# Retention's key block: 120 identity products on TensorE against 32 transposing DMAs

## Chip, cores and metric

The kernel runs on the 8 cores of one Trainium2 chip, each core on its own batch element, with no traffic between cores. The metric is the device time of the slowest core in microseconds.

## What is computed

A decoder block: a feed-forward layer, then two token mixers side by side (retention and differential attention), a gated merge, a second feed-forward layer and a final norm. The change lies in the retention. Per head (4 of them, key width 256, value width 512) the sequence of 2048 tokens is walked in 16 chunks of 128:

```python
def step(R, inp):
    qc, kc, vc = inp
    intra = jnp.einsum('bhcd,bhsd->bhcs', qc, kc) * decay_intra
    o = (jnp.einsum('bhcs,bhse->bhce', intra, vc)
         + jnp.einsum('bhcd,bhde->bhce', qc, R) * xi)
    R = R * g_chunk + jnp.einsum('bhsd,bhse->bhde', kc * zeta, vc)
    return R, o
```

The product with `R` wants the keys with the key width on the partitions; the update of `R` wants the same keys with the tokens on the partitions, so one of the two forms has to be transposed.

## The kernel before

Every engine runs a program written out by hand, in a fixed order, with semaphores between them. The stages are: load and transpose of x, first feed-forward layer, retention (`pe_ret`, `act_ret`, `dve_ret`, `pool_ret`, `sp_ret`), attention, merge, second feed-forward layer, output.

Retention runs over `q` = 0..63: head `q // 16`, chunk `n = q % 16`, block `b = q // 4` of four chunks (512 tokens). TensorE's order for one `q` is: the key-query product (`L919`, 2 matmuls into bank 2), the two identity products that transpose the chunk's keys into bank 6 (`L925`, none for `n` = 15), the three projections of chunk `q + 4` (`L891`, `L894`, 24 matmuls of 512 columns), the product with the values (`L936`), the product with the state (`L940`, none for `n` = 0), and the update product (`L947`, none for `n` = 15). A block's keys `r_kT` (two halves of the key width, `dq` = 0 and 1, each 128 x 512 bf16) are written by VectorE at `c` = 2 and 3 of the block before, while TensorE is four chunks ahead with the projections. ScalarE copies bank 6 into `r_k2` times `gam ** 128` (`L986`); the update product reads `r_k2`. VectorE updates the state `r_R32` (`L1040`), casts it to `r_Rbf` (`L1043`) and later forms the gated output `r_gtd` (`L1017`) of chunk `q - 3`.

SyncE's queue takes `r_gtd` chunk by chunk and transposes it by DMA into `r_gst` (`L1102`, 128 x 512 bf16). After the fourth chunk of a block it waits until all four have landed and stores the block (`L1106`). A second pair of `r_gst` tiles takes the next block. GpSimd loads the next head's weights when `q % 16` = 0, casting from float32 on the way: 1 MB for the gate (`pool_ret_gate`, `L836`, at heads 0 to 2) and 2 MB for queries, keys and values (`pool_ret_in`, `L823`, at heads 1 and 2); at head 3 it loads the first attention weights.

`R_UPD[q]` is the number of updates ahead of chunk `q`; `r_kv` counts update products; `r_wait_proj(eng, s, p)` waits until projection `p` has left its PSUM bank.

Of the kernel before, what the change touches and what calls it, by code (L numbers as in the profile page):

```python
# [8 lines left out]
AF = mybir.ActivationFunctionType  # L9
ALU = mybir.AluOpType  # L10
AX = mybir.AxisListType
F32, BF16 = dt.float32, dt.bfloat16
# [407 lines left out]
def pe_norm_pair(pe, t, s, i, m):  # L420

    tb, j = divmod(m, 4)
    if j == 0 and tb:
        pe.wait_ge(s.n_sd[i], tb)
    elif m == 0 and i == 1:
        pe.wait_ge(s.mod, 5)
    elif m == 0 and i == 2:
        pe.wait_ge(s.m_u, 32)
    pe.wait_ge(s.n_add[i], m + 1)
    pe.matmul(t.ps[7][:, :], lhsT=t.ones32[:, :], rhs=t.sq[2 * m % 4][:, :], start=j == 0,  # L430
              stop=j == 3).then_inc(s.n_mm[i], 1)
# [351 lines left out]
R_UPD = [sum(1 for x in RQ if x < q) for q in range(65)]  # L783
# [28 lines left out]
def r_wait_proj(eng, s, p):  # L812
    e, n = R_EVAC[p]
    eng.wait_ge(s.r_ea if e == "act" else s.r_ed, n)
# [84 lines left out]
def pe_ret(pe, t, s):  # L899
    pe.wait_ge(s.const_b, 32)  # L900
    pe_ret_proj(pe, t, s, 0, (0, 1))
    pe_norm_pair(pe, t, s, 1, 14)
    pe_norm_pair(pe, t, s, 1, 15)
    pe_ret_proj(pe, t, s, 0, (2,))
    for q in range(1, 4):
        pe_ret_proj(pe, t, s, q)
    for q in range(64):
        b, c = divmod(q, 4)
        bi, cs, n = b % 2, slice(c * 128, (c + 1) * 128), q % 16
        qT, kT, v = t.r_qT[bi], t.r_kT[bi], t.r_v[bi]  # L910
        if c == 0:
            r_wait_proj(pe, s, 3 * (q + 1))
            r_wait_proj(pe, s, 3 * (q + 3))
        if q == 0:
            r_wait_proj(pe, s, 5)
        if q >= 1:
            pe.wait_ge(s.r_PT, q)
        for dq in range(2):
            i = pe.matmul(t.ps[2][:, 0:128], lhsT=kT[:, dq, cs], rhs=qT[:, dq, cs], start=dq == 0, stop=dq == 1)  # L919
        i.then_inc(s.r_qk, 1)  # L920
        if n != 15:
            if R_UPD[q] >= 1:
                pe.wait_ge(s.r_k2, R_UPD[q])
            for dq in range(2):
                i = pe.transpose(out=t.psT6[:, dq * 128:(dq + 1) * 128], in_=kT[:, dq, cs], identity=t.idb[:, :])  # L925
            i.then_inc(s.r_kt, 1)
        if q + 4 < 64:
            pe_ret_proj(pe, t, s, q + 4)
        else:
            for i in range(3 * (q - 60), 3 * (q - 59)):  # L930
                pe_diff_proj(pe, t, s, 0, i)
        pe.wait_ge(s.r_PT, q + 1)
        if q >= 1:
            pe.wait_ge(s.r_osb, q)
        r_wait_proj(pe, s, 3 * q + 1)
        i = pe.matmul(t.ps[3][:, :], lhsT=t.r_PT[q % 2][:, :], rhs=v[:, c, :], start=True, stop=n == 0)  # L936
        if n > 0:
            pe.wait_ge(s.r_R, 4 * R_UPD[q])
            for dq in range(2):
                i = pe.matmul(t.ps[3][:, :], lhsT=qT[:, dq, cs], rhs=t.r_Rbf[:, dq, :], start=False, stop=dq == 1)  # L940
        i.then_inc(s.r_o, 1)
        if n != 15:
            pe.wait_ge(s.r_k2, R_UPD[q] + 1)
            if n == 0 and q:
                pe.wait_ge(s.r_R, 4 * R_UPD[q])
            for dq in range(2):
                i = pe.matmul(t.ps[4 + dq][:, :], lhsT=t.r_k2[R_UPD[q] % 2][:, dq * 128:(dq + 1) * 128], rhs=v[:, c, :],  # L947
                              start=True, stop=True)
            i.then_inc(s.r_kv, 1)

# [24 lines left out]
def act_ret(act, t, s):  # L975
    for q in range(4):
        act_ret_proj(act, t, s, q)
    for q in range(64):
        n = q % 16
        if n != 15:  # L980
            u = R_UPD[q]
            act.wait_ge(s.r_kt, u + 1)
            if u >= 2:
                act.wait_ge(s.r_kv, u - 1)
            gam = 1.0 - 2.0 ** (-5 - q // 16)
            act.activation(out=t.r_k2[u % 2][:, :], in_=t.psT6[:, 0:256], func=AF.Copy,  # L986
                           scale=float(gam ** 128)).then_inc(s.r_k2, 1)
        if q + 4 < 64:
            act_ret_proj(act, t, s, q + 4)
        if q >= 2:  # L990
            act_ret_e2(act, t, s, q - 2)
        act.wait_ge(s.r_o, q + 1)
        if q >= 2:
            act.wait_ge(s.r_bn, q - 1)
            act.wait_ge(s.r_nbf, q - 1)
        act.activation(out=t.r_osb[q % 2][:, :], in_=t.ps[3][:, :], func=AF.Identity,
                       scale=t.xi[:, q // 16:q // 16 + 1]).then_inc(s.r_osb, 1)
    act_ret_e2(act, t, s, 62)
    act_ret_e2(act, t, s, 63)
# [28 lines left out]
def dve_ret_state(dve, t, s, q):  # L1028
    h, n, u = q // 16, q % 16, R_UPD[q]
    gam = 1.0 - 2.0 ** (-5 - h)  # L1030
    if n == 15:
        return
    if n == 0:
        dve.wait_ge(s.r_zero, h + 1)
    else:
        dve.wait_ge(s.r_R, 4 * u)
    dve.wait_ge(s.r_kv, u + 1)
    dve.wait_ge(s.r_o, q + 1)
    for dq in range(2):
        dve.scalar_tensor_tensor(out=t.r_R32[:, dq, :], in0=t.r_R32[:, dq, :], scalar=float(gam ** 128),  # L1040
                                 in1=t.ps[4 + dq][:, :], op0=ALU.mult, op1=ALU.add).then_inc(s.r_R, 1)
        dve.wait_ge(s.r_R, 4 * u + 2 * dq + 1)
        dve.tensor_copy(out=t.r_Rbf[:, dq, :], in_=t.r_R32[:, dq, :]).then_inc(s.r_R, 1)  # L1043


def dve_ret_stats(dve, t, s, q):
# [44 lines left out]
        eng.wait_ge(s.r_tg[k], 16 * 32)  # L1091


def sp_ret(sp, d, t, s):
    for b in range(16):
        h, tb = divmod(b, 4)
        if b >= 2:
            sp.wait_ge(s.rsp[b % 2], 16 * (b // 2))
        for c in range(4):
            q = 4 * b + c  # L1100
            sp.wait_ge(s.r_gtd, q + 1)
            sp.dma_start_transpose(out=t.r_gst[b % 2][:, :, c * 128:(c + 1) * 128],  # L1102
                                   in_=t.r_gtd[q % 2][:, :]).then_inc(s.r_tg[q % 2], 16)
        for k in range(2):
            sp.wait_ge(s.r_tg[k], 16 * (2 * b + 2))
        sp.dma_start(out=d.ret_sp[tb, :, h * 4:(h + 1) * 4, :], in_=t.r_gst[b % 2][:, :, :]).then_inc(s.rsp[b % 2], 16)  # L1106
        if b == 14:
            sp.wait_ge(s.d_z, 3)
            sp_diff_ali(sp, d, t, s, 0)
# [322 lines left out]
def dve_diff(dve, t, s):  # L1432
    dve.wait_ge(s.neglam, 1)
    dve.wait_ge(s.sublnx, 1)
    dve.wait_ge(s.r_k2, 60)
    dve.memset(t.ps[6][:, 2 * ACC:3 * ACC], 1.0).then_inc(s.d_mset, 1)
    for p in range(8 * NS + 2):
        if p == 1:
            dve.wait_ge(s.d_z, 6)
        if p == 2:  # L1440
            dve.wait_ge(s.rsp[1], 16 * 8)
        for h, i, lo, hi in pieces_at(p, MID):
            if hi == 8:
                dve_diff_evac(dve, t, s, h, i)
        if epi_at(p - 2) is not None:
            dve_diff_epi2(dve, t, s, epi_at(p - 2))
            dve_diff_epi3(dve, t, s, epi_at(p - 2))
        if epi_at(p - 1) is not None:
            dve_diff_epi1(dve, t, s, epi_at(p - 1))
# [397 lines left out]
def memory(nc):  # L1847
    t = Bag()
# [34 lines left out]
    f = Arena(nc, A, top)  # L1883
# [18 lines left out]
    r = Arena(nc, A, C)  # L1902
# [3 lines left out]
    t.r_sg = [r(f"r_sg{k}", [128, 4, 512], BF16) for k in range(2)]  # L1906
    t.r_R32 = r("r_R32", [128, 2, 512], F32)
    t.r_Rbf = r("r_Rbf", [128, 2, 512], BF16)
    t.r_k2 = [r(f"r_k2{k}", [128, 256], BF16) for k in range(2)]
    t.r_PT = [r(f"r_PT{k}", [128, 128], BF16) for k in range(2)]  # L1910
    t.r_gtd = [r(f"r_gtd{k}", [128, 512], BF16) for k in range(2)]
    t.r_st = [r(f"r_st{k}", [128, 6], F32) for k in range(2)]
# [1 line left out]
    r = Arena(nc, N, top)  # L1914
    t.r_osb = [r(f"r_osb{k}", [128, 512], F32) for k in range(2)]
    t.r_nbf = [r(f"r_nbf{k}", [128, 512], BF16) for k in range(2)]
    t.r_gst = [r(f"r_gst{k}", [128, 4, 512], BF16) for k in range(2)]
    f = Arena(nc, A, C)
    t.d_dst = [f(f"d_dst{k}", [128, S], BF16) for k in range(2)]
    t.m_g0 = [f("m_g00", [128, 8, 512], BF16)]  # L1920
# [8 lines left out]
    f = Arena(nc, C, top)  # L1929
# [14 lines left out]
             for n in range(2)]  # L1944
    t.psum = nc.alloc_psum_tensor("psum", [128, 4096], F32)
    t.ps = [t.psum[:, i * 512:(i + 1) * 512] for i in range(8)]
    t.psT6 = t.ps[6][:, :].bitcast(BF16)
    t.psT7 = t.ps[7][:, :].bitcast(BF16)
    return t

# [1 line left out]
def semaphores(nc, es):  # L1952
    s = Bag()

    def one(name):
        return es.enter_context(nc.semaphore(name))
# [11 lines left out]
    s.n_sq, s.n_add, s.n_mm, s.n_sd, s.n_rs = ([one(f"{n}{i}") for i in range(4)] for n in ("n_sq", "n_add", "n_mm", "n_sd", "n_rs"))  # L1968
    s.nT, s.nA = ([one(f"{n}{i}") for i in range(4)] for n in ("nT", "nA"))
    s.f_pa, s.f_pb, s.f_po, s.f_silu, s.f_act, s.f_res = ({i: one(f"{n}{i}") for i in (0, 2)} for n in ("f_pa", "f_pb", "f_po", "f_silu", "f_act", "f_res"))  # L1970
    s.r_pj, s.r_ea, s.r_ed, s.r_qk, s.r_PT, s.r_kt, s.r_k2 = (one(n) for n in ("r_pj", "r_ea", "r_ed", "r_qk", "r_PT", "r_kt", "r_k2"))
    s.r_kv, s.r_R, s.r_o, s.r_osb, s.r_bn, s.r_ag, s.r_var = (one(n) for n in ("r_kv", "r_R", "r_o", "r_osb", "r_bn", "r_ag", "r_var"))
    s.r_pow, s.r_nm, s.r_nbf, s.r_gtd, s.r_zero = (one(n) for n in ("r_pow", "r_nm", "r_nbf", "r_gtd", "r_zero"))
    s.d_z, s.d_mset, s.d_pj, s.d_ev, s.d_sc, s.d_exp, s.d_pv = (one(n) for n in ("d_z", "d_mset", "d_pj", "d_ev", "d_sc", "d_exp", "d_pv"))
# [112 lines left out]
```

## Time and profile before

| | |
|---|---|
| median of 3 runs | 2370.6 us (2370.59 to 2370.62) |
| time of the profiled execution | 2371.32 us |
| its span on the slowest core (core 3) | 2369.8 us; the other cores 2361.6 to 2369.0 us |
| granted TensorE clock, mean of the cores | 0.974 (core 3) to 0.981 |
| busy | TensorE 95%, VectorE 42%, ScalarE 35%, GpSimd 14% |
| retention, as TensorE sees it | from about 596 us to 1013 us |

The span lies 0.8 us under the median and 1.5 us under the profiled execution's own time. Busy time of TensorE counts every matmul with its pipeline tail, so the distance between the starts of matmuls tells what one costs, and not its duration.

### The profile page before, as it was taken

The page shows a single profiled execution, that of the slowest core. Times are in us where ns is not written, and L with a number is a line of the kernel's source. Part 1 is how long each engine was busy: PE and PEld are TensorE (multiplying, and loading weights), DVE is VectorE, ACT ScalarE, POOL GpSimd, SP SyncE. Part 2 cuts the span into 40 slices and gives each one's busy share as a digit, 9 for nine tenths or more (in the row PEclk, how much of TensorE's full clock was granted, in tenths as well). Part 3 has the DMA queues.
Part 4 walks back from the last instruction along what each step waited for, and adds up shares of the span by engine and source line. Part 5 has one row for each costly group of instructions (what it writes and reads, how often), then busy time and mean ns, then how long its engine had stood idle before and what let it go on. Part 6 is the DMA issues. An engine that isn't in the chain of part 4 may idle for free.

```text
span 2369.8 us, 38360 instructions; the slowest of 8 cores (2361.6 to 2369.8 us)
## 1 busy us (share of the span) xinstructions
PE 2250.6 (95%) x13632; PEld 1109.6 (47%) x13632; DVE 1005.2 (42%) x1714; ACT 823.6 (35%) x1183; POOL 332.3 (14%) x337
## 2 busy tenths in 40 slices
PE   4899999998999999989999999899999999999986
PEld 3444444443444444445556565344444444444433
DVE  3423142446566666643343333222237342245255
ACT  4410101135444444346567776111115301110222
POOL 1100000122011111222223323000012000000011
PEclk6899999999999999999999999999999999999988
DMA  9855543741025523212222214988750224231002
GB/s 225 117 83 78 72 67 59 107 54 18 21 46 85 85 56 52 50 56 34 33 33 33 38 29 65 232 198 210 213 143 9 40 33 71 36 54 19 1 28 115
DMA packets 183655, 177.59 MB, mean 75 GB/s; under 512 B 81512, under 2 KB 162408, under 8 KB 178864
## 3 DMA queue, kind: packets, MB, share of 16 engines
q0 software_dynamic: 111088, 85.01, 26.8%
q1 hardware_dynamic: 72384, 90.13, 12.9%
q8 instruction: 116, 1.90, 0.3%
q14 instruction: 67, 0.55, 0.1%
HBM read 226.56 MB, written 20.97 MB: 104 GB/s over the span
## 4 chain that ended last, share of the span: by engine, by line
PE 87%; DVE 5%; DMA 3%; issue 2%; POOL 1%; ACT 1%; DVEq 0%; POOLq 0%; SPq 0%; ACTq 0%
PE psum L587 13%; PE psum L559 12%; PE psum L565 12%; PE psum L894 9%; PE psum L1322 5%; PE psum L1529 5%; PE psum L891 4%; PE psum L1516 4%; PE psum L1265 4%; PE psum L1292 3%; PE psum L1269 2%; PE psum L1545 2%; PE psum L1580 2%; DMA xs<-x 2%; PE psum L430 1%
## 5 line engine op out<-in xcount | busy, mean ns | idle before, releaser
L559 PE MATMUL psum<-hT,wA 128*128 128x512 bf16 x1408 | 334.1, 380 | 6.6 <-DVE hT L253 3.3
L617 ACT ACTIVATE sa<-psum 128x512 bf16<-128x512 f32 x176 | 104.7, 596 | 671.3 <-PE psum L559 671.3
L565 PE MATMUL psum<-hT,wA 128*128 128x512 bf16 x1408 | 332.6, 379 | 0.0
L627 DVE TENSOR_TENSOR actb<-psum,sa 128x512 bf16<-128x512 f32 x176 | 121.4, 691 | 475.9 <-PE psum L565 465.6
L587 PE MATMUL psum<-actb,wB 128*128 128x512 bf16 x1408 | 321.1, 388 | 2.0 <-DVE actb L627 2.0
L636 DVE SCALAR_TENSOR_TENSOR xT<-psum,gatef,xT 128x512 f32<-128x512 f32 x256 | 191.8, 750 | 128.1 <-PE psum L587 114.2
L587 PEld LDWEIGHTS psum<-actb,wB 128*128 128x128 bf16 x1408 | 139.9, 100 | 180.7 <-issue 27.7
L1379 ACT ACTIVATE d_P<-psum,abias 128x1024 bf16<-128x1024 f32 x200 | 194.2, 986 | 73.2 <-PE psum L1307 37.2
L559 PEld LDWEIGHTS psum<-hT,wA 128*128 128x128 bf16 x1408 | 136.9, 98 | 172.0 <-issue 10.3
L565 PEld LDWEIGHTS psum<-hT,wA 128*128 128x128 bf16 x1408 | 137.8, 98 | 166.4 <-issue 0.5
L1322 PE MATMUL psum<-d_V,d_P 128*128 128x129 bf16 x2176 | 178.0, 222 | 4.3 <-DVE d_oall L1407 4.1
L1322 PEld LDWEIGHTS psum<-d_V,d_P 128*128 128x128 bf16 x2176 | 136.4, 98 | 59.5 <-issue 41.5
L1265 PE MATMUL psum<-hT,wB 128*128 128x512 bf16 x512 | 143.2, 384 | 2.7 <-DVE d_Q L1395 1.7
L1379 ACT ACTIVATE d_P<-psum 128x1024 bf16<-128x1024 f32 (+1 forms) x120 | 106.9, 896 | 73.9 <-PE psum L1296 41.2
L1040 DVE SCALAR_TENSOR_TENSOR r_R<-r_R,psum 128x512 f32<-128x512 f32 x120 | 82.0, 683 | 111.5 <-PE psum L947 111.5
L894 PE MATMUL psum<-wA,hT 128*128 128x512 bf16 x512 | 122.6, 383 | 4.2 <-ACT r_v L959 4.2
L1529 PE MATMUL psum<-m_g,wA 128*128 128x512 bf16 x512 | 114.6, 382 | 10.6 <-DMA m_g<-ret_sp 10.6
L1292 PE MATMUL psum<-d_Q,d_K 64*128 64x512 bf16 (+3 forms) x640 | 115.2, 356 | 6.8 <-ACT d_P L1379 3.7
L891 PE MATMUL psum<-hT,wA 128*128 128x512 bf16 x512 | 121.0, 379 | 0.0
L1595 ACT ACTIVATE m_s<-psum 128x512 f32<-128x512 f32 x64 | 38.1, 597 | 237.5 <-DVE m_y L1631 185.0
L1621 DVE TENSOR_TENSOR m_s<-psum,m_s 128x512 f32<-128x512 f32 x32 | 22.1, 692 | 194.7 <-PE psum L1529 194.7
L861 POOL TENSOR_TENSOR r_mv<-r_mv,nhalf 128x1 f32<-128x1 f32 x64 | 47.3, 739 | 380.7 <-DVE r_mv L1055 380.7
(151 smaller groups left out, 2664.3 us busy)
## 6 DMA issues: line engine op xcount, KB each, us to landing
m_g<-ret_sp SPq DMA_DIRECT2D x32, 1024.0 KB, 5.5
wA<-w_ffn_in POOLq DMA_DIRECT2D x20, 1024.0 KB, 15.9
wC<-w_cond POOLq DMA_DIRECT2D x14, 1024.0 KB, 9.2
wB<-w_ffn_out POOLq DMA_DIRECT2D x10, 1024.0 KB, 15.1
m_din<-diff_sp SPq DMA_DIRECT2D x12, 768.0 KB, 8.1
xs<-x SPq DMA_DIRECT2D x16, 512.0 KB, 11.5
ret_sp<-r_gst SPq DMA_DIRECT2D x16, 512.0 KB, 2.7
out<-ost SPq DMA_DIRECT2D x16, 512.0 KB, 2.7
```

The costliest lines, as they stand in the source:

```text
L559: a = pe.matmul(pa[:, :], lhsT=wa[:, kc, ft * 128:(ft + 1) * 128], rhs=t.hT[:, kc, tsl(tb)], start=kc == 0, stop=kc == KC - 1)
L565: b = pe.matmul(pb[:, :], lhsT=wb[:, kc, ft * 128:(ft + 1) * 128], rhs=t.hT[:, kc, tsl(tb)], start=kc == 0, stop=kc == KC - 1)
L587: o = pe.matmul(po[:, :], lhsT=wo[:, ft, dc * 128:(dc + 1) * 128], rhs=t.actb[q % 2][:, ft, tsl(tb)], start=(q, ft) == terms[0], stop=(q, ...
L627: dve.tensor_tensor(out=t.actb[c % 2][:, ft, tsl(tb)], in0=t.ps[2 + n % 2][:, :], in1=t.sa[n % 2][:, :], op=ALU.mult).then_inc(s.f_act[i], 1)
L636: dve.scalar_tensor_tensor(out=t.xT[:, dc, tsl(tb)], in0=t.ps[OUT_BANK[m]][:, :], scalar=t.gatef[:, i * 8 + dc:i * 8 + dc + 1], in1=t.xT[: ...
L891: i = pe.matmul(r_bank(t, p)[:, :], lhsT=w[:, kc, cc * 128:(cc + 1) * 128], rhs=t.hT[:, kc, tsl(tb)], start=kc == 0, stop=kc == KC - 1)
L894: i = pe.matmul(r_bank(t, p)[:, :], lhsT=t.hT[:, kc, tok], rhs=(wv if part == 1 else wg)[:, kc, :], start=kc == 0, stop=kc == KC - 1)
L1265: m = pe.matmul(bank[:, :], lhsT=w[:, kc, :], rhs=t.hT[:, kc, tsl(tb)], start=kc == 0, stop=kc == KC - 1)
L1292: i = pe.matmul(banks[m][:, off:512], lhsT=t.d_K[k][half[m], kk], rhs=t.d_Q[k][half[m], q], start=True, stop=j < 0 and h >= N_EXT)
L1322: i = pe.matmul(acc(t, slot, 129), lhsT=t.d_P[g % 4][:, m, j * 128:(j + 1) * 128], rhs=t.d_V[qkv_set(h)][:, kt, 0:129], start=kt == 0 and ...
L1379: act.activation(out=t.d_P[g % 4][:, :, off:512], in_=t.psum[:, 1024 * (g % 2):1024 * (g % 2 + 1)].rearrange("p (m c) -> p m c", m=2)[:, : ...
L1529: i = pe.matmul(t.ps[4 + yc][:, :], lhsT=wro[:, half * 8 + kc, yc * 128:(yc + 1) * 128], rhs=src[:, kc, :], start=half == 0 and kc == 0, s ...
```

## The change

The two identity products of a chunk and ScalarE's copy of their result go away, with semaphores `r_kt` and `r_k2` and the tile pair `r_k2`. Instead SyncE transposes each half of a block's keys straight from `r_kT` with one DMA (128 x 512 bf16) into `r_k[dq]`. There is one pair of tiles `r_k`, one for each half and none for a second block, so the transposes of block `b` wait until the last update product of block `b - 1` (`r_kv`). They stand in SyncE's queue behind the first `r_gtd` transpose of block `b - 1`, ahead of the second. The update product waits for them (`r_kd`). The factor `gam ** 128` moves from the keys into VectorE's cast of the state.

```diff
 def pe_ret(pe, t, s):
-        if n != 15:
-            if R_UPD[q] >= 1:
-                pe.wait_ge(s.r_k2, R_UPD[q])
-            for dq in range(2):
-                i = pe.transpose(out=t.psT6[:, dq * 128:(dq + 1) * 128], in_=kT[:, dq, cs], identity=t.idb[:, :])
-            i.then_inc(s.r_kt, 1)
...
         if n != 15:
-            pe.wait_ge(s.r_k2, R_UPD[q] + 1)
+            pe.wait_ge(s.r_kd, 32 * (b + 1))
             if n == 0 and q:
                 pe.wait_ge(s.r_R, 4 * R_UPD[q])
             for dq in range(2):
-                i = pe.matmul(t.ps[4 + dq][:, :], lhsT=t.r_k2[R_UPD[q] % 2][:, dq * 128:(dq + 1) * 128], rhs=v[:, c, :],
+                i = pe.matmul(t.ps[4 + dq][:, :], lhsT=t.r_k[dq][:, c, :], rhs=v[:, c, :],
                               start=True, stop=True)
 def act_ret(act, t, s):
-        n = q % 16
-        if n != 15:
-            u = R_UPD[q]
-            act.wait_ge(s.r_kt, u + 1)
-            if u >= 2:
-                act.wait_ge(s.r_kv, u - 1)
-            gam = 1.0 - 2.0 ** (-5 - q // 16)
-            act.activation(out=t.r_k2[u % 2][:, :], in_=t.psT6[:, 0:256], func=AF.Copy,
-                           scale=float(gam ** 128)).then_inc(s.r_k2, 1)
 def dve_ret_state(dve, t, s, q):
-        dve.tensor_copy(out=t.r_Rbf[:, dq, :], in_=t.r_R32[:, dq, :]).then_inc(s.r_R, 1)
+        dve.tensor_scalar(out=t.r_Rbf[:, dq, :], in0=t.r_R32[:, dq, :], scalar1=float(gam ** 128), scalar2=None,
+                          op0=ALU.mult).then_inc(s.r_R, 1)
+def sp_ret_k(sp, t, s, b, dq):
+
+    if b >= 1:
+        sp.wait_ge(s.r_kv, R_UPD[4 * b])
+    r_wait_proj(sp, s, 3 * (4 * b + 2 + dq))
+    sp.dma_start_transpose(out=t.r_k[dq][:, :, :],
+                           in_=t.r_kT[b % 2][:, dq, :]).then_inc(s.r_kd, 16)
 def sp_ret(sp, d, t, s):
+    sp_ret_k(sp, t, s, 0, 0)
+    sp_ret_k(sp, t, s, 0, 1)
     for b in range(16):
         h, tb = divmod(b, 4)
         if b >= 2:
             sp.wait_ge(s.rsp[b % 2], 16 * (b // 2))
         for c in range(4):
             q = 4 * b + c
+            if b < 15 and c == 1:
+                sp_ret_k(sp, t, s, b + 1, 0)
+                sp_ret_k(sp, t, s, b + 1, 1)
             sp.wait_ge(s.r_gtd, q + 1)
```

The tiles `r_k` take the room of `r_k2` and 1 KB behind `r_gst`; nothing else moves. One wait on `r_k2` at the start of `dve_diff` goes away too.

## Rows read from the trace of the kernel before

**Rows 1.** The page: shares of the chain of work that ended last, by engine.

```profile
PE 87%; DVE 5%; DMA 3%; issue 2%; POOL 1%; ACT 1%; DVEq 0%; POOLq 0%; SPq 0%; ACTq 0%
```

**Rows 2.** Stretch of retention: length, PE, PEld, DVE, ACT, POOL busy, clock, DMA.

```profile
590.00:1010.00 420.00, 416.45 (x2179) 197.59 (x2177) 257.99 (x650) 194.08 (x337) 64.36 (x82) 1.00 0.31 56
```

**Rows 3.** TensorE in retention: the identity products, and all of its waits.

```profile
L925 PE MATMUL psum<-idb,r_kT 128*128 128x128 bf16 x120 | 16.5, 219 | 0.0
...
PE psum L1269 <- DVE d_Q L1395: 2.3, 2, 1.3
```

**Rows 4.** TensorE in order of time, end of chunk 19 and chunk 20: start, us, line.

```profile
724.54 0.59 PE L947 MATMUL psum<-r_v,r_k 128*128 128x512 bf16 x2
724.98 0.28 PE L919 MATMUL psum<-r_qT,r_kT 128*128 128x128 bf16 x2
725.09 0.28 PE L925 MATMUL psum<-idb,r_kT 128*128 128x128 bf16 x2
725.20 1.89 PE L891 MATMUL psum<-hT,wA 128*128 128x512 bf16 x8
...
731.03 0.59 PE L947 MATMUL psum<-r_v,r_k 128*128 128x512 bf16 x2
```

**Rows 5.** The same one head later, chunk 36.

```profile
833.83 0.59 PE L947 MATMUL psum<-r_v,r_k 128*128 128x512 bf16 x2
```

**Rows 6.** VectorE: the state's cast, and the nearest scaling of float32 from SBUF.

```profile
L1043 DVE CAST r_Rbf<-r_R x120: 426/427/1902, 603.6 to 1009.7; 128x512 bf16<-128x512 f32 x120
...
L253 DVE TENSOR_SCALAR hT<-xn,gs,modT 128x512 bf16<-128x512 f32 x10 | 4.6, 538 | 0.2 <-DVE gs L347 0.2
```

**Rows 7.** SyncE's queue in order of time (x4: from the first to the fourth).

```profile
698.81 19.69 SPq L1102 DMA_TRANSPOSE r_gst<-r_gtd  x4
...
726.65 18.13 SPq L1102 DMA_TRANSPOSE r_gst<-r_gtd  x4
...
776.04 20.59 SPq L1102 DMA_TRANSPOSE r_gst<-r_gtd  x4
...
828.59 18.65 SPq L1102 DMA_TRANSPOSE r_gst<-r_gtd  x4
```

**Rows 8.** SyncE's transposes: all, then landings of those of 717.3, 726.7, 729.7, 828.6, 832.5.

```profile
L1102 SPq DMA_TRANSPOSE r_gst<-r_gtd x64: 1173/1176/2078, 620.6 to 1022.3; - x64
...
DMA to landing us min/median/max: 2.4/2.4/9.1
...
DMA to landing us min/median/max: 8.8/8.8/8.8
...
DMA to landing us min/median/max: 6.9/6.9/6.9
...
DMA to landing us min/median/max: 4.2/4.2/4.2
...
DMA to landing us min/median/max: 7.2/7.2/7.2
...
DMA to landing us min/median/max: 3.8/3.8/3.8
```

**Rows 9.** GpSimd's loads issued after 704 us: issue, and the last one's landing.

```profile
705.34 2.63 POOL L823 DMA_DIRECT2D wA<-w_in  x3
...
wA<-w_in POOLq DMA_DIRECT2D x1, 1024.0 KB, 23.5
```

**Rows 10.** TensorE behind two earlier waits, and one stretch behind the first with its clock.

```profile
585.37 3.57 PE L894 MATMUL psum<-wA,hT 128*128 128x512 bf16 x8 [4.19 <-ACT r_v L959]
...
591.20 1.89 PE L891 MATMUL psum<-hT,wA 128*128 128x512 bf16 x8
...
1023.45 0.29 PE L1292 MATMUL psum<-d_Q,d_K 64*128 64x256 bf16 x2 [3.18 <-ACT d_P L1379]
...
1023.98 1.91 PE L1265 MATMUL psum<-hT,wB 128*128 128x512 bf16 x4
...
589.00:590.00 1.00, 1.00 (x3) 0.30 (x2) 0.00 (x0) 0.60 (x1) 0.00 (x0) 0.50 0.00 0
```

More of the change, by code:

```diff
@@ L1434, in dve_diff @@
     dve.wait_ge(s.sublnx, 1)
-    dve.wait_ge(s.r_k2, 60)
     dve.memset(t.ps[6][:, 2 * ACC:3 * ACC], 1.0).then_inc(s.d_mset, 1)
@@ L1908, in memory @@
     t.r_Rbf = r("r_Rbf", [128, 2, 512], BF16)
-    t.r_k2 = [r(f"r_k2{k}", [128, 256], BF16) for k in range(2)]
+    t.r_k = [r("r_k0", [128, 4, 128], BF16)]
     t.r_PT = [r(f"r_PT{k}", [128, 128], BF16) for k in range(2)]
@@ L1917, in memory @@
     t.r_gst = [r(f"r_gst{k}", [128, 4, 512], BF16) for k in range(2)]
+    t.r_k.append(r("r_k1", [128, 4, 128], BF16))
     f = Arena(nc, A, C)
@@ L1946, in memory @@
     t.ps = [t.psum[:, i * 512:(i + 1) * 512] for i in range(8)]
-    t.psT6 = t.ps[6][:, :].bitcast(BF16)
     t.psT7 = t.ps[7][:, :].bitcast(BF16)
@@ L1970, in semaphores @@
     s.f_pa, s.f_pb, s.f_po, s.f_silu, s.f_act, s.f_res = ({i: one(f"{n}{i}") for i in (0, 2)} for n in ("f_pa", "f_pb", "f_po", "f_silu", "f_act", "f_res"))
-    s.r_pj, s.r_ea, s.r_ed, s.r_qk, s.r_PT, s.r_kt, s.r_k2 = (one(n) for n in ("r_pj", "r_ea", "r_ed", "r_qk", "r_PT", "r_kt", "r_k2"))
+    s.r_pj, s.r_ea, s.r_ed, s.r_qk, s.r_PT = (one(n) for n in ("r_pj", "r_ea", "r_ed", "r_qk", "r_PT"))
+    s.r_kd = one("r_kd")
     s.r_kv, s.r_R, s.r_o, s.r_osb, s.r_bn, s.r_ag, s.r_var = (one(n) for n in ("r_kv", "r_R", "r_o", "r_osb", "r_bn", "r_ag", "r_var"))
```

## The prediction

> **What bounds the kernel now.** I read the page first, for the chain that ended last: TensorE holds 87% of it and DMA 3% [rows 1]. Then the table of busy times by stretch, because the change touches one stage only: from 590 to 1010 us TensorE is busy for 416.5 of 420 us at a granted clock of 1.00, that is 2.4 GHz, VectorE for 258 and ScalarE for 194, and the DMA engines for 0.31 of the stretch [rows 2]. Then TensorE's groups and waits inside retention: the only wait is 2.3 us at the very end, for VectorE, in attention's first projections [rows 3]. So retention runs at the pace of TensorE's instructions. What TensorE no longer does comes off the end, and each wait that it gets is added to it. Last I read SyncE's queue and the landings, since that is where the work goes.
>
> **What it takes off TensorE.** The 120 identity products are 60 pairs, one for each chunk but the last of a head. Their busy time of 16.5 us [rows 3] contains pipeline tails and is not their price. In order of time, the key-query pair starts at 724.98, the identity pair at 725.09, the projection at 725.20 [rows 4]: a pair costs 0.11 us, and the four small matmuls follow each other every 0.055 us, so the neighbours close up when two of them go. 60 x 0.11 = 6.6 us. The bounds: nothing, if the projection's first weights then became what it waits for (the same 0.055 us spacing in front of 512 columns speaks against that), and 60 x 2 x 0.219 = 26 us by the mean duration, which the starts exclude. I take 6.6.
>
> VectorE's page of the Trainium skill ("VectorE: DVE Perf Modes", The three transpose paths and the rules behind it) puts a 128 x 128 transpose at 390 ns on TensorE and 1309 ns by DMA, and advises TensorE where the result may lie in PSUM, which speaks against this change. By its 390 ns the products would be worth 120 x 0.39 = 47 us, by the row 6.6; the row decides, since these products stream behind one another.
>
> **Edits at nothing.** ScalarE's 60 copies lie on an engine busy for 46% of the stretch, and nothing waited for them in rows 3. The state's cast becomes a multiplication: 427 ns now; the nearest scaling of float32 from SBUF to bf16 took 538 ns, with two operands [rows 6]. Between 427 and 538 I take 427, since one constant is less than two operands. At 538 it is 0.22 us more in a chunk of 6.48 us, in which VectorE is idle for some 2.5 us; were that cover gone, 60 x 0.22 = 13 us.
>
> **What it adds: a deadline for SyncE.** There is one pair of tiles, so the transposes of a block start after the last update product of the block before, and must have landed at its own first one. A chunk takes 6.48 us: the update products of chunks 20 and 36 start at 731.03 and 833.83 [rows 4, 5], 16 chunks of which one has no state product (0.43) and one no update and no identity pair (0.54): (102.80 + 0.97) / 16 = 6.486.
>
> *A block without weight loads*, block 7. The first transpose of the outputs of block 6 is issued at 776.04 [rows 7] and keeps the queue for 1.18 us, to 777.2 [rows 8]. The update product of chunk 27 starts at 731.03 + 7 x 6.48 = 776.4, and ends, 0.59 later, at 777.0. So the two key transposes are issued at 777.2 and 778.4, and the second lands 2.4 us behind its issue [rows 8], at 780.8. It is wanted at 782.9, less some 0.3 for the load of weights and the saved pair: 1.8 us to spare. Block 4, the first of a head, is the tightest: its queue is free at 698.81 + 1.18 [rows 7], its second transpose lands at 703.6, and chunk 16 wants it at 731.03 - 4 x 6.48 - 0.3 = 704.8. 1.2 us to spare, and the loads of the next head come only behind it. These 13 blocks cost nothing. What is queued behind them in SyncE is the second transpose of outputs, which comes due some 4 us later in each chunk.
>
> *Blocks 5 and 9*, the second of heads 1 and 2, fall into the loads. GpSimd issues 3 MB after 704 us; the last megabyte, issued at about 707, lands 23.5 us later, near 730.6 [rows 9]. In that time the outputs' transposes land late: that of 717.3 after 8.8 us, at 726.1 [rows 8]. SyncE waits for it, as it wants to store block 3, and so the first transpose of block 4's outputs is issued only at 726.65 [rows 7], well behind update product 19, which is over at 725.1 [rows 4]. The key transposes of block 5 then follow at about 728.0 and 729.2. The two that stood around this place landed at 726.65 + 6.9 = 733.5 and 729.7 + 4.2 = 733.9 [rows 8], 0.4 us apart, behind the end of the load. With two more between them, at 0.4 each, the second key transpose lands at 734.3. Chunk 20 wants it at 731.03 - 0.2 for the weights, and, as TensorE has saved five pairs since it set off the loads, 0.55 earlier: 730.3. **TensorE idles for 4.0 us.** Bounds: landing 2.4 us after issue, at 731.6, idle 1.3; landing after 8.8 us, at 738.0, idle 7.7. I choose the rows of the same microseconds. One head later, the same: issues at 828.59 [rows 7] + 1.2 = 829.8 and 831.0; the neighbours landed at 828.59 + 7.2 = 835.8 and 832.5 + 3.8 = 836.3 [rows 8]; so 836.6, wanted at 833.83 - 0.2 - 0.55 = 833.1 [rows 5]. **Idle 3.5 us**, bounds 0.3 and 6.7. Head 3 loads only 0.75 MB, and heads' third blocks find the queues empty.
>
> On how two issuers share an engine, the Trainium skill ("DMA: Bandwidth & Descriptors", Queues, rings and completion order) says that an engine alternates between the rings by packet. By that rule a transpose would pass through the load at about half the rate; the 8.8 us against 2.4 us in the same load show a longer delay than a halved rate of a short transfer.
>
> *The clock.* Behind a wait of 4.19 us TensorE took 591.20 - 585.37 = 5.83 us for 16 matmuls that take 3.45 at full clock (8 every 1.73, rows 4), at a granted clock of 0.50, the 1.2 GHz level [rows 10]: 2.4 us lost. Behind one of 3.18 us four matmuls took 1.91 instead of 1.04, 0.9 us, and more may follow them. I take 2.0 for each of the two stalls, 4.0 in all; bounds 0 and 4.8.
>
> **Sum.** -6.6 + 4.0 + 3.5 + 4.0 = +4.9 us. Nothing downstream takes it in: attention, merge and the loads of the last stages are set off by TensorE's progress. Against the span: 2369.8 + 4.9 = 2374.7; against the profiled execution's own 2371.3, which lies 0.7 over the median: 2376.2; against the median of 2370.6: **2375.5 us**. A measurement of this kernel tells 0.2%, 4.7 us, from no change.
>
> **Rivals.**
> 1. *Both stalls, at full clock.* A stall near 3 us may leave the clock alone. -6.6 + 7.5 = +0.9: 2371.5. For it: I know only two gaps. Against: both lost time.
> 2. *Faster: the key transposes meet their deadline*, or nearly. The deciding point is a landing within 2.4 us of the issue for block 9 (then 0.3 idle), and a first issue 1.3 us earlier for block 5. Price: -6.6 + 0 to 1.6, so 2364.0 to 2365.6. For it: the load's last byte is near, and the slowest core may change. Against: four landings of 3.8 to 8.8 us just there.
> 3. *Every block waits.* If the scaling delays the outputs or two transposes in a row land later than 2.4 us, by over 1.2 us in block 4 or 1.8 in the others, each of the 13 further blocks waits. At 1 us each, 2375.5 + 13 = 2388.5. Against: the slack above.
> 4. *The identity pairs were hidden.* The projection then starts no earlier: no -6.6, but stalls 0.55 shorter each; 2370.6 + 6.4 + 4.0 = 2381.0. Against: the 0.055 us steps.
>
> **From this to the numbers.** The forecast case 0.42, its own range 2372.5 to 2379 (idle 2.5 to 5 in each block); rival 1, 0.22; rival 2, 0.18; rival 3, 0.09; rival 4, 0.09. The range runs from rival 2's 2364 to 2382, over rival 4, and leaves out rival 3 and the farthest bounds. Faster by over 0.2%: rival 2 and a little of rival 1, 0.20. Slower: 0.27 of the forecast case (above 2375.3), rivals 3 and 4: 0.45. Within: the rest, 0.35.
>
> **What the new profile would show.** The projection 0.11 us behind the key-query product instead of 0.22, in every chunk. TensorE waiting for the key transposes at the update product, twice, for 3 to 5 us, in chunks 20 and 36, and the granted clock at 0.50 behind both. A head of 16 chunks in 102.8 - 1.65 = 101.15 us where nothing stalls (heads 0 and 3). The cast at 0.43 us. Landings of 2.4 us in the 13 other blocks. The prediction is wrong if the waits stand at other chunks, if they are under 2 us, if the clock stays at 1.00 behind them, or if another core with earlier landings sets the time.

## The result and the profile after

The changed kernel takes 2379.2 us (median) against 2370.6 us of the kernel before; the ratio is 1.0032, 95% interval 1.0020 to 1.0044. It is slower by some 0.3%, 7.6 us by the ratio. In some executions of either kernel one die ran at a lower granted clock and took longer (two of the changed kernel's six, at 2421.3 and 2668.5 us); the ratios leave them out, and so do the medians of the table below, where the changed kernel has 2377.9 us. The forecast was 2375.5 us, in a range of 2364 to 2382. In the profiled execution core 0 is the slowest with a span of 2378.4 us; the eight spans run from 2361.6 to 2378.4 us, where before they lay between 2361.6 and 2369.8 us.

The whole change of the program lies in one stage, and there is a measure of that stage free of the rest: the time from the first to the last key-query product of a core, in the group of that line. The line of before, core 3, has 1006.3 - 596.4 = 409.9 us (all eight cores: 409.9 to 410.0); of after, core 0, it has 1017.2 - 595.2 = 422.0 us.

```profile
L919 PE MATMUL psum<-r_qT,r_kT x128: 219/219/219, 596.4 to 1006.3; 128*128 128x128 bf16 x128
```

```profile
L919 PE MATMUL psum<-r_qT,r_kT x128: 219/219/314, 595.2 to 1017.2; 128*128 128x128 bf16 x128
```

By core, 0 to 7, the changed kernel needs 422.0, 421.3, 412.0, 412.4, 413.0, 411.9, 416.1 and 414.7 us. So every core lost in this stage, by 2 to 12 us. That cores 2, 3 and 5 have shorter spans than before comes from the rest of the kernel, where the program is the same: span less stage is 1951.6 to 1959.9 us by core before, and 1949.6 to 1957.0 after. Next the waits of TensorE in that stage on core 0 (waited for, us in total, times, longest); the 2.3 us of before [rows 3] have a new companion of 11.4 us:

```profile
PE psum L941 <- DMA r_k<-r_kT: 11.4, 2, 6.1
PE psum L1269 <- DVE d_Q L1395: 1.4, 1, 1.4
PE psum L894 <- DVE r_kT L992: 0.5, 2, 0.3
```

The longest is in chunk 36, the other in chunk 20. TensorE of core 0 in order of time, which answers to [rows 4]:

```profile
727.84 0.59 PE L934 MATMUL psum<-r_Rbf,r_qT 128*128 128x512 bf16 x2
733.69 1.01 PE L941 MATMUL psum<-r_v,r_k 128*128 128x512 bf16 x2 [5.25 <-DMA r_k<-r_kT]
734.49 0.42 PE L919 MATMUL psum<-r_qT,r_kT 128*128 128x128 bf16 x2
734.71 3.62 PE L891 MATMUL psum<-hT,wA 128*128 128x512 bf16 x8
...
740.41 1.89 PE L894 MATMUL psum<-wB,hT 128*128 128x512 bf16 x8
...
743.22 0.28 PE L919 MATMUL psum<-r_qT,r_kT 128*128 128x128 bf16 x2
743.33 1.89 PE L891 MATMUL psum<-hT,wA 128*128 128x512 bf16 x8
...
844.29 1.01 PE L941 MATMUL psum<-r_v,r_k 128*128 128x512 bf16 x2 [6.12 <-DMA r_k<-r_kT]
```

Two things are to be seen. At 743.22 and 743.33 the projection follows the key-query product after 0.11 us, with nothing between. And behind the wait, update, key-query product and 16 projection matmuls take 740.41 - 733.69 = 6.7 us instead of 4.0. The stretch table says why (length, then the busy time of five engines with their instructions, and the granted clock in the seventh place): 0.50, the 1.2 GHz level.

```profile
735.00:738.00 3.00, 3.00 (x8) 1.06 (x7) 2.79 (x6) 0.00 (x0) 0.00 (x0) 0.50 0.00 0
```

SyncE's queue on core 0 shows where the key transposes stand (answers to [rows 7]), then the landings of the outputs' transposes of 818.1 and 824.5, and of the two key transposes of 839.3 and 840.6:

```profile
725.33 0.32 SPq L1106 DMA_DIRECT2D ret_sp<-r_gst  x1
725.80 1.27 SPq L1102 DMA_TRANSPOSE r_gst<-r_gtd  x1
727.22 2.54 SPq L1085 DMA_TRANSPOSE r_k<-r_kT  x2
...
836.41 0.32 SPq L1106 DMA_DIRECT2D ret_sp<-r_gst  x1
837.21 1.89 SPq L1102 DMA_TRANSPOSE r_gst<-r_gtd  x1
839.25 2.53 SPq L1085 DMA_TRANSPOSE r_k<-r_kT  x2
```

```profile
DMA to landing us min/median/max: 9.7/10.8/11.8
...
DMA to landing us min/median/max: 3.6/4.0/4.4
```

The last output transpose of block 7 lands 11.8 us after 824.5, at 836.3; SyncE waits for it, stores, sends the first output transpose of block 8 and only then the keys of block 9. The update product wanted the keys at 844.29 - 6.12 = 838.2, before the first of them was even issued. So in this stall the wait in the queue is the larger part, and the landing, 3.6 us after 840.6, the smaller. Core 1 shows it purely: its last output transpose of block 7 was issued at 822.5 and landed after 13.2 us, SyncE issued the keys only at 838.0 and 839.3, and these landed in 2.4 to 2.6 us, as in a quiet stretch:

```profile
DMA to landing us min/median/max: 13.2/13.2/13.2
...
835.80 0.32 SPq L1106 DMA_DIRECT2D ret_sp<-r_gst  x1
836.60 1.25 SPq L1102 DMA_TRANSPOSE r_gst<-r_gtd  x1
838.01 2.50 SPq L1085 DMA_TRANSPOSE r_k<-r_kT  x2
...
DMA to landing us min/median/max: 2.4/2.5/2.6
...
841.89 1.01 PE L941 MATMUL psum<-r_v,r_k 128*128 128x512 bf16 x2 [5.75 <-DMA r_k<-r_kT]
```

On all eight cores the last output transpose of block 3 landed after 8.4 to 11.9 us and that of block 7 after 8.3 to 13.2, but the key transposes of block 5 after 2.4 to 6.1 and those of block 9 after 2.4 to 4.4. What the load holds up is for the most part the outputs' transposes, and SyncE's wait for them holds up the keys.

### The profile page after: what moved, and what is told of

It is laid out like the page before. It is cut to its first block, busy times and chain, and to the rows that moved or that the text cites. A ratio compares the mean times of both kernels' runs of the same rounds, so it can differ in the third digit from the quotient of the medians.

```text
span 2378.4 us, 37757 instructions; the slowest of 8 cores (2361.6 to 2378.4 us)
## 1 busy us (share of the span) xinstructions
PE 2228.6 (94%) x13293; PEld 1098.3 (46%) x13512; DVE 1004.8 (42%) x1714; ACT 806.9 (34%) x1123; POOL 332.2 (14%) x337
## 4 chain that ended last, share of the span: by engine, by line
PE 84%; DVE 5%; DMA 4%; issue 3%; ACT 2%; POOL 1%; SPq 0%; DVEq 0%; POOLq 0%; ACTq 0%
PE psum L587 12%; PE psum L565 12%; PE psum L559 12%; PE psum L894 8%; PE psum L1322 5%; PE psum L1528 5%; PE psum L1515 4%; PE psum L1265 4%; PE psum L891 4%; PE psum L1292 3%; PE psum L1269 2%; PE psum L1544 2%; DMA xs<-x 2%; PE psum L1579 2%; PE psum L430 1%
## 5 line engine op out<-in xcount | busy, mean ns | idle before, releaser
L587 PE MATMUL psum<-actb,wB 128*128 128x512 bf16 x1377 | 315.2, 385 | 3.7 <-DVE actb L627 2.0
L1265 PE MATMUL psum<-hT,wB 128*128 128x512 bf16 x462 | 129.2, 382 | 4.4 <-DVE d_V L1390 1.3
L1528 PE MATMUL psum<-m_g,wA 128*128 128x512 bf16 x502 | 115.0, 384 | 11.8 <-DMA m_g<-ret_sp 11.1
## 6 DMA issues: line engine op xcount, KB each, us to landing
wC<-w_cond POOLq DMA_DIRECT2D x14, 1024.0 KB, 11.4
```

The costliest lines, as they stand in the source:

```text
L587: o = pe.matmul(po[:, :], lhsT=wo[:, ft, dc * 128:(dc + 1) * 128], rhs=t.actb[q % 2][:, ft, tsl(tb)], start=(q, ft) == terms[0], stop=(q, ...
L1265: m = pe.matmul(bank[:, :], lhsT=w[:, kc, :], rhs=t.hT[:, kc, tsl(tb)], start=kc == 0, stop=kc == KC - 1)
L1528: i = pe.matmul(t.ps[4 + yc][:, :], lhsT=wro[:, half * 8 + kc, yc * 128:(yc + 1) * 128], rhs=src[:, kc, :], start=half == 0 and kc == 0, s ...
```

## The experiments

| kernel | median us, without the longer executions | ratio to before (95%) | first to last key-query product, us |
|---|---|---|---|
| before | 2370.6 | | 409.9 to 410.0 |
| changed | 2377.9 | 1.0032 (1.0020 to 1.0044) | 411.9 to 422.0 |
| e1, loads cut | 2367.3 | 0.9984 (0.9974 to 0.9994) | 405.5 to 405.6 |
| e2, before with loads cut | 2371.3 | 1.0014 (0.9995 to 1.0032) | 409.9 to 410.0 |
| e3, no key transposes | 2365.8 | 0.9979 (0.9970 to 0.9988) | 405.5 to 405.6 |
| e4, stalls filled | 2375.5 | 1.0024 (1.0012 to 1.0035) | 412.4 to 418.3 |
| e5, e1 and key copy first | 2363.6 | 0.9969 (0.9958 to 0.9980) | 403.2 to 404.3 |
| e6, before, key copy first | 2369.7 | 0.9992 (0.9982 to 1.0001) | 409.2 to 409.3 |
| e7, second pair | 2391.1 | 1.0078 (1.0043 to 1.0113) | 410.5 to 421.8 |
| e8, second pair, early | 2374.8 | 1.0018 (1.0008 to 1.0028) | 405.5 to 418.4 |
| e9, load four chunks later | 2376.3 (one run) | | 409.6 to 419.7 |
| e10, e5 and e8 | 2362.8 | 0.9971 (0.9961 to 0.9982) | 403.2 to 403.3 |

The medians stand beside the kernel before on the same chips, at 2370.9 us (e1 to e4), 2370.8 (e5 to e8) and 2368.9 (e9 and e10). The stage, in the last column, is read from one execution of each kernel.

**e1, the loads of the next head cut up.** The last argument names the parts that are loaded: (0, 1) are the weights of queries and keys, (2,) those of values.

```diff
-            if 1 <= h < 3:
-                pool_ret_in(pool, d, t, s, h + 1)
...
+        if 1 <= h < 3 and q % 16 == 4:
+            pool_ret_in(pool, d, t, s, h + 1, (0, 1))
+        if 1 <= h < 3 and q % 16 == 8:
+            pool_ret_in(pool, d, t, s, h + 1, (2,))
```

> The changed kernel with the loads of queries', keys' and values' weights for the next head cut up: the gate's 1 MB where it was, 1 MB four chunks later, 1 MB eight chunks later, so that no load is under way when a block's key transposes are due. Theory (the stalls come from key transposes caught in the 3 MB load): no wait of TensorE for r_k at chunks 20 and 36, granted clock 1.00 through retention, 6.6 us under the kernel before: 2364. Rival 1 (the key transposes cost time by themselves, by traffic or by slower chunks, wherever they lie): stays near 2376 to 2379. Rival 2 (only part of the wait is the load's): waits of 1 to 2 us remain, 2366 to 2370.

No core waits for `r_k` any more, and the stage takes 405.5 us on all of them. The changed kernel is now faster than the one before, by 0.16%. So the stalls are the load's doing. The theory put it too narrowly, though: core 1 above has its stall with key transposes that landed in 2.4 us, so it is not only these that are caught in the load, but the outputs' transposes ahead of them. And the stage gains 4.4 us, and not the 6.6 of my theory.

**e2, the same cut in the kernel before.**

> The kernel before with the same cut of the loads. Theory: nothing in it waits for the loads or for what they delay, so 2370.6, a ratio of 1.000 within 0.1%. Rival (the loads already cost the kernel before something, so that the gain of the cut kernel is not the change's): faster by 1 us or more.

409.9 to 410.0 us, no change: the gain of e1 is the change's own. The ratio's interval holds 1.

**e3, the key transposes left out but for block 0.** All update products read the keys of block 0, so the state differs from the reference's.

```diff
-            if b < 15 and c == 1:
-                sp_ret_k(sp, t, s, b + 1, 0)
-                sp_ret_k(sp, t, s, b + 1, 1)
...
-            pe.wait_ge(s.r_kd, 32 * (b + 1))
+            pe.wait_ge(s.r_kd, 32)
```

> The changed kernel with the key transposes of block 0 alone; the update products of all blocks read the keys of block 0, so the state is another one. It shows what TensorE, ScalarE and VectorE gain without any deadline. Theory: 60 pairs at 0.11 us, 6.6 us under before, 2364.0, on every core. Rival (the pairs were hidden behind weight loads of TensorE): 2370.6. Rival (the pairs cost more than their starts show): under 2362.

Again 405.5 to 405.6 us, as in e1: 30 DMA transposes beside the work of the other engines cost nothing, as long as nobody waits for them. And 4.4 us is what the change can give at all in this order of the instructions. Where the other 2.2 us went, a chunk of e1 on core 0 shows, one in which VectorE copies keys out of PSUM:

```profile
617.24 0.59 PE L944 MATMUL psum<-r_v,r_k 128*128 128x512 bf16 x2
617.67 0.28 PE L922 MATMUL psum<-r_qT,r_kT 128*128 128x128 bf16 x2
...
619.51 1.89 PE L897 MATMUL psum<-wA,hT 128*128 128x512 bf16 x8
...
620.28 0.28 DVE L1057 TENSOR_TENSOR r_PT<-psum,m 128x128 bf16<-128x128 f32 x1
620.48 0.68 DVE L995 TENSOR_TENSOR r_kT<-psum,kdec 128x512 bf16<-128x512 f32 x1
...
621.31 1.89 PE L897 MATMUL psum<-wC,hT 128*128 128x512 bf16 x8
```

The third projection starts 1.80 us behind the second, 0.07 more than eight matmuls need (1.73). It writes the bank that the key copy empties, and the copy ends at 620.48 + 0.68 = 621.16, 0.15 ahead of that start. VectorE's chain of state updates begins with the update product and not with the projections. In the same chunk of the kernel before the copy ends at 616.01 + 0.68 = 616.69, 0.19 ahead of the projection at 616.88:

```profile
616.01 0.68 DVE L1007 TENSOR_TENSOR r_kT<-psum,kdec 128x512 bf16<-128x512 f32 x1
...
616.88 1.89 PE L894 MATMUL psum<-wC,hT 128*128 128x512 bf16 x8
```

If the projection can't start nearer than 0.15 behind the copy, the slack was 0.04 us. Without the identity pair the projections come 0.11 us nearer to VectorE's chain, and 0.04 of it is gained and 0.07 lost. The distances between the key-query products of the chunks, before against e1 on core 0, add up to what is measured: 30 chunks are shorter by the full 0.11 us, 24 with a key copy by 0.04 to 0.05, and six not at all (chunks 7 and 54, where the two waits of 0.3 us for `r_kT` lie in e1, and 59 to 62, of which the last three wait for VectorE's `d_Q`). That makes 4.4.

**e5, the key copy ahead of the masking,** with the cut loads of e1:

```diff
+        if q + 4 < 64 and q % 4 >= 2:
+            dve_ret_kT(dve, t, s, q + 4)
         dve.wait_ge(s.r_qk, q + 1)
...
-        if q + 4 < 64 and q % 4 >= 2:
-            dve_ret_kT(dve, t, s, q + 4)
```

> The changed kernel with the loads cut up as in the first experiment, and VectorE's copy of the keys out of PSUM put ahead of its masking of the key-query product. The trace of the cut kernel shows TensorE 0.07 us late at the third projection in the 30 chunks with a key copy, and 0.25 us at two more, because that copy frees the bank. Theory: those 2.5 us come back: every chunk takes 6.37 us, 6.6 us under the kernel before, 2364, and 2 to 3 us under the cut kernel. Rival (the 0.07 us come from something else, such as weight loads): the same 6.43 us in those chunks and 2367.

The stage takes 403.2 to 403.3 us on four cores, 6.7 under before and 2.3 under e1. The other four wait for key transposes once, for 0.2 to 0.9 us, for instance core 5 in chunk 32:

```profile
804.31 0.59 PE L944 MATMUL psum<-r_v,r_k 128*128 128x512 bf16 x2 [0.93 <-DMA r_k<-r_kT]
```

**e6, the same order in the kernel before.**

> The kernel before with the key copy ahead of the masking. Theory: there the bank was free in time, by a few hundredths of a us, since the identity pair lay ahead of the projections; so no change, 2370.6, ratio 1.000. Rival (the order on VectorE was already costing the kernel before): faster by 1 us or more.

0.7 us less in the stage, within the measurement as a whole (0.9992, interval to 1.0001). So the order had cost the kernel before 0.7 us, and it costs the changed one 2.3 (405.5 to 403.2). With the key copy first in both kernels the change is worth 409.2 - 403.2 = 6.0 us: 0.11 in 55 of the 60 chunks with a pair, and nothing in chunks 7, 54 and the last three.

**e4, the two stalls filled with matmuls,** 16 of them that nobody reads:

```diff
+        if q in (20, 36):
+            for kc in range(16):
+                pe.matmul(t.ps[6][:, :], lhsT=t.idb[:, :], rhs=t.hT[:, kc % 8, 0:512], start=True, stop=True)
         if n != 15:
             pe.wait_ge(s.r_kd, 32 * (b + 1))
```

> The changed kernel with 16 more matmuls of 512 columns into a bank that nobody reads, 3.45 us, ahead of the wait for the key transposes at chunks 20 and 36 alone. Theory (a stall costs its length and some 2.5 us more by the lower clock behind it): the idle time shrinks by 3.45 us on cores that waited longer and the clock stays at 1.00, so 4 to 5 us faster than the changed kernel, near 2374.5; cores that waited for less than 3.45 us lose the difference. Rival (the lower clock is not the idle time's doing): no faster than the changed kernel, 2378 to 2380, with the clock at 0.5 behind the wait all the same.

On core 0 the stall is gone and the full clock stays: the projections behind it follow each other every 1.73 us.

```profile
729.22 3.62 PE L938 MATMUL psum<-hT,idb 128*128 128x512 bf16 x16
732.67 0.59 PE L944 MATMUL psum<-r_v,r_k 128*128 128x512 bf16 x2
...
733.21 1.89 PE L891 MATMUL psum<-hT,wA 128*128 128x512 bf16 x8
734.94 1.89 PE L894 MATMUL psum<-wA,hT 128*128 128x512 bf16 x8
736.67 1.89 PE L894 MATMUL psum<-wB,hT 128*128 128x512 bf16 x8
```

Its stage takes 413.4 us: 405.5 + 2 x 3.45 + 0.9 of remaining wait = 413.3. The lower clock behind a stall is thus the idle time's doing. The kernel as a whole comes out 2.4 us under the changed one, with intervals that overlap, and not the 4 to 5 us expected: core 2 still waited 3.8 us in this execution, at 418.3 us, and behind the longer of its two waits, 2.71 us, the first eight matmuls took 3.21 us instead of 1.73.

**e7, a second pair of tiles** for odd blocks from 5 on, nothing moved in the queue:

```diff
-        sp.wait_ge(s.r_kv, R_UPD[4 * b])
+        sp.wait_ge(s.r_kv, R_UPD[4 * b if b < 5 else 4 * (b - 1)])
...
-    sp.dma_start_transpose(out=t.r_k[dq][:, :, :],
+    sp.dma_start_transpose(out=t.r_k[r_pair(b)][dq][:, :, :],
```

> The changed kernel with a second pair of tiles for the transposed keys (odd blocks from 5 on), at the same place in SyncE's queue. Theory: in the load what holds the key transposes of blocks 5 and 9 is not the last update product, which is over 1.5 us earlier, but SyncE's wait for the outputs of the block before and the crowd on the DMA engines; so the same waits of 2 to 6 us at chunks 20 and 36, and the same time as the changed kernel, 2376 to 2380. Rival (the single pair is the cause): no waits, 2367.

The waits are as they were, on core 1 for instance:

```profile
PE psum L946 <- DMA r_k<-r_kT: 10.5, 2, 5.4
```

So the single pair is not what makes blocks 5 and 9 late. The time of the whole kernel says nothing about it: the profiled execution took 2398.7 us, and there cores 4 and 5 had a granted clock of 0.962 and 0.963 and began retention some 25 us late. The executions behind its ratio run from 2378.6 to 2401.9 us.

**e8, the second pair and a place ahead of the store.** The key transposes of block `b + 2` go in front of the wait for the landings of block `b`:

```diff
+        if b < 14:
+            sp_ret_k(sp, t, s, b + 2, 0)
+            sp_ret_k(sp, t, s, b + 2, 1)
         for k in range(2):
             sp.wait_ge(s.r_tg[k], 16 * (2 * b + 2))
```

> The changed kernel with the second pair, and the key transposes put into SyncE's queue ahead of the wait for the outputs and the store of the block before. They are then issued as soon as VectorE has copied the keys, some 5 us earlier at blocks 5 and 9, still inside the load. Theory: landing after some 8.8 us, near the deadline: waits of 0 to 2 us instead of 2 to 6, granted clock mostly kept, 2367 to 2371. Rival (an early issue does not help while the load runs): waits as before, 2376 to 2380.

Core 2 does not wait at all (405.5 us), core 0 still waits 8.5 us. There the keys of block 5 are issued at 715.6 and 718.9, some 10 us earlier than in the changed kernel and in the middle of the load; the issues themselves take up to 4.3 us, and the landings 14.6 and 14.7 (8.3 to 16.4 over the eight cores):

```profile
L1090 SPq DMA_TRANSPOSE r_k<-r_kT x2: 1849/3060/4272, 715.6 to 718.9; - x2
...
DMA to landing us min/median/max: 14.6/14.7/14.7
```

The early issue takes part of the stalls away and does not remove them, and the time stays above the 2367 to 2371 expected. My 8.8 us for a landing inside the load was too short for several transposes in a row: now the keys themselves are caught in the load, where in the changed kernel it was the outputs ahead of them.

**e9, the whole load four chunks later,** uncut, at `q % 16 == 4`.

> The changed kernel with the whole 3 MB load of heads 1 and 2, uncut, issued four chunks later. Theory (the load alone picks the victims): no wait of TensorE at chunks 20 and 36, the same waits of 1 to 6 us and the same clock drop at chunks 24 and 40, and a stretch from the first to the last key-query product of 411 to 423 us, as in the changed kernel. Rival (blocks 5 and 9 are late for a reason of their own, such as the change of head): waits stay at chunks 20 and 36.

The waits move with it, to chunks 24 and 40, on core 6 (and none is left in chunks 20 and 36):

```profile
756.89 0.59 PE L942 MATMUL psum<-r_v,r_k 128*128 128x512 bf16 x2 [1.53 <-DMA r_k<-r_kT]
...
865.17 1.01 PE L942 MATMUL psum<-r_v,r_k 128*128 128x512 bf16 x2 [6.51 <-DMA r_k<-r_kT]
```

Four cores show another 0.7 to 1.4 us in chunk 32, ahead of which no load is issued in this kernel, and one of them 0.7 us in chunk 28, after the load; neither is explained.

**e10, the edits of e5 and e8 together.**

> Cut loads, key copy ahead of the masking, and the second pair of tiles with the early place in SyncE's queue. Against the version without the last two, in which two cores waited 0.8 and 0.9 us once. Theory: the remaining waits go, from first to last key-query product 403.2 us on all cores, 2363, a ratio of 0.997 to the kernel before. Rival (transposes of keys ahead of the store delay the outputs, and so VectorE): 2365 or more.

403.2 to 403.3 us on all eight cores, no wait for keys anywhere. 0.9971 against e5's 0.9969: the two can't be told apart as a whole. The changed kernel in either form beats both kernels of the case.

## Why the prediction came out as it did, step by step

**What bounds the stage, and where the stalls lie: as forecast.** TensorE's stream was the bound, the two long waits stand at the update products of chunks 20 and 36, the granted clock is 0.50 behind both on core 0, and e9 and e1 show that the load puts them there.

**The saving of 6.6 us: mis-sized, 4.4 us measured** (409.9 to 405.5, e1 and e3). The 0.11 us of a pair is right: it is gained in full in 30 chunks of e1, and in 55 between e6 and e5. The step that failed is "the neighbours close up": I priced what stands in TensorE's stream and checked only weights as a bound, not the banks that the projections need back. VectorE's key copy had a slack of 0.04 us ahead of the third projection before. I had put VectorE's cover at 2.5 us in a chunk, an average; the instruction that others wait for had next to nothing. e5 gave 2.3 us back, of which the kernel before gains 0.7 by the same move; like against like the change is worth 6.0.

**The idle times of 4.0 and 3.5 us: mis-sized on the cores that set the end, 5.25 and 6.12 us.** On core 3, from whose rows I worked, they were 2.9 and 1.2 us. The idle time differs by core, from 1.1 to 5.3 us in chunk 20 and from 1.2 to 6.1 in chunk 36, and the metric takes the slowest of eight cores, so the worst draw counts, while I summed one core's rows. The part of the working that failed is the split into issue and landing. I let the keys land with their neighbours, 5.1 and 5.6 us after the second issue, and took the issue from core 3's rows. In the run most key landings were shorter (2.4 to 6.1 us), and the issue was the late one: for block 9 on core 0 "issued at 829.8 and 831.0" became 839.3 and 840.6. Some 5 us of that are the shift of the whole stage behind the first stall, by which the keys are also wanted later (838.2 instead of 833.1); the other 4 are the wait for the outputs, 11.8 us instead of the 7.9 of before's rows, in a queue that is served in order. Core 3 was the slowest before; its stage is 2.5 us longer after, and its span 3.0 us shorter, by the rest of the kernel.

**The clock, 4.0 us: close.** Core 0: 422.0 - 409.9 = 12.1 us; less the 11.4 of idle time, plus the 4.4 saved, leaves 5.1, which is 2.55 for each stall (2.7 by the rows of chunk 20, against a forecast of 2.0). e4 shows the cause.

**Sum.** Forecast -6.6 + 4.0 + 3.5 + 4.0 = +4.9; core 0: -4.4 + 5.25 + 6.12 + 5.1 = +12.1, and the slowest core of all went from 2369.8 to 2378.4, +8.6. On core 0 every term missed in the same direction, 7.2 us in all. Outside the stage core 0 took 3.5 us less than core 3, the slowest, had taken before, and that the number still lies within the range is in part luck.

**The rivals.** *Both stalls at full clock* is refuted on the cores that set the time; single waits of 1.05 and 1.19 us did leave the clock alone. *Faster* happened on no core of the profiled execution: the shortest stage is 411.9 us against 409.9. *Every block waits* did not happen; the slack of 1.2 us for the first block of a head, though, was too thin, as chunk 32 shows in e5 and e9, and in the changed kernel on cores 2 and 3 (1.05 and 0.61 us); why a transpose takes 4.3 us there with no load under way stays open. *The identity pairs were hidden* is refuted by e3, though a third of their price was. The cast cost 427 ns as before, and ScalarE's copies nothing. On the Trainium skill's 390 ns for a transpose on TensorE (VectorE: DVE Perf Modes, The three transpose paths and the rules behind it): the 6.0 us between e6 and e5 for 120 products are 50 ns each, so in this stream the figure doesn't apply. On the advice of the same page of the Trainium skill, to use TensorE where the result may lie in PSUM: the changed kernel bears it out, 0.3% slower, and e10 shows the DMA path ahead, once the large load is cut up.

## What to carry to other kernels

Work that is moved from a busy engine to a queue gets a deadline, and the deadline has to hold against the worst landing on the worst core, above all of what the queue waits for ahead of it, and not against the median of quiet stretches. When a few hundredths are taken out of a saturated stream, look for the buffer that the stream wants back and who frees it: its slack is a matter of one instruction's end, not of an engine's mean load. And a large load is often free to be cut and moved; here that alone turned a loss of 0.3% into a gain of 0.16% (e1), and with the key copy moved it became 0.3% (e5).

## What the hardware showed that I had not expected

A transpose of 128 KB lands in 2.4 us in a quiet stretch. Inside a casting load of 3 MB the one that SyncE waits for took 8.3 to 13.2 us over the eight cores, and the two key transposes that e8 issues in a row there took 8.3 to 16.4, with the issue itself stretched from 1.2 to 4.3 us on core 0. Behind an idle time of 2.30 us on core 2, at chunk 36, the clock fell as well:

```profile
833.95 1.01 PE L941 MATMUL psum<-r_v,r_k 128*128 128x512 bf16 x2 [2.30 <-DMA r_k<-r_kT]
834.76 0.42 PE L919 MATMUL psum<-r_qT,r_kT 128*128 128x128 bf16 x2
834.97 2.99 PE L891 MATMUL psum<-hT,wA 128*128 128x512 bf16 x8
837.80 1.89 PE L894 MATMUL psum<-wA,hT 128*128 128x512 bf16 x8
```

From 833.95 to 837.80 it took 3.85 us for 2.27 us of work at full clock, so a stall of 2.3 us cost 3.9. On core 3, a stall of 2.93 us was followed by the update at full clock and the drop came one microsecond into the work. The length of the wait alone does not tell: on core 5 a wait of 2.31 us in chunk 20 cost nothing more, and one of 2.09 us in chunk 36 was followed by eight matmuls in 838.69 - 835.32 = 3.37 us instead of 1.73:

```profile
730.93 0.59 PE L941 MATMUL psum<-r_v,r_k 128*128 128x512 bf16 x2 [2.31 <-DMA r_k<-r_kT]
...
731.47 1.89 PE L891 MATMUL psum<-hT,wA 128*128 128x512 bf16 x8
733.20 1.89 PE L894 MATMUL psum<-wA,hT 128*128 128x512 bf16 x8
...
834.78 0.59 PE L941 MATMUL psum<-r_v,r_k 128*128 128x512 bf16 x2 [2.09 <-DMA r_k<-r_kT]
...
835.32 3.57 PE L891 MATMUL psum<-hT,wA 128*128 128x512 bf16 x8
838.69 1.93 PE L894 MATMUL psum<-wA,hT 128*128 128x512 bf16 x8
```
